# Moments of the convolution's LayerNorm: tiles summed singly, or joined in pairs first

**Trace summary.** One profiled execution on the slowest core, in us unless ns is written; L12 is line 12 of the kernel. 1 busy time (PEld: TensorE's weight loads), 2 busy tenths in 40 slices (PEclk: granted clock), 3 DMA queues, 4 the chain that ended last, 5 costly groups with the idle time before them and its releaser, 6 DMA issues.

```text
span 2671.7 us, 48186 instructions
## 1 busy us (share of the span) xinstructions
PE 2606.7 (98%) x17564; PEld 2563.2 (96%) x17564; DVE 1556.8 (58%) x2562; ACT 1128.9 (42%) x1858; POOL 334.5 (13%) x227
## 2 busy tenths in 40 slices
PE   8999899999999999999989989999999999999997
PEld 7999799999999999999979869999999999999997
DVE  7899666666644454444566746666665444444544
ACT  5555644444433343433354534444444333434333
POOL 5777101221000000000010000022210000000001
PEclk9999999999999999999989959999999999999998
DMA  8444244444544444454433213444445434444542
GB/s 279 139 153 141 87 153 137 150 149 147 174 150 135 141 143 154 144 183 151 140 131 110 95 32 126 142 149 146 144 150 174 151 123 148 151 150 148 174 151 83
DMA packets 115067, 382.44 MB, mean 143 GB/s; under 512 B 29472, under 2 KB 29856, under 8 KB 114720
## 3 DMA queue, kind: packets, MB, share of 16 engines
q1 hardware_dynamic: 95328, 373.20, 42.4%
q0 software_dynamic: 992, 6.25, 0.7%
q10 hardware_dynamic: 18688, 2.21, 0.6%
HBM read 375.32 MB, written 8.27 MB: 144 GB/s over the span
## 4 chain that ended last, share of the span: by engine, by line
PE 95%; DVE 2%; ACT 1%; DMA 1%; POOL 1%; issue 0%; ACTq 0%; SPq 0%; DVEq 0%; POOLq 0%
PE acc L438 30%; PE acc L440 30%; PE acc L439 29%; DMA w_raw<-in_w_in 1%; PE acc L464 1%; PE acc L465 1%; PE acc L466 1%; PE ot L734 0%; PE ot L736 0%; POOL w_lo L336 0%; PE pt L633 0%; PE pt L563 0%; PE st L529 0%; PE sc L623 0%; PE ot L532 0%
## 5 line engine op out<-in xcount | busy, mean ns | idle before, releaser
L438 PE MATMUL acc<-xh,w_hi 128*128 128x320 f32 (+1 forms) x3584 | 1116.2, 311 | 0.0
L440 PE MATMUL acc<-xh,w_lo 128*128 128x320 f32 (+1 forms) x3584 | 1111.6, 310 | 0.0
L439 PE MATMUL acc<-xl,w_hi 128*128 128x320 f32 (+1 forms) x3584 | 1108.8, 309 | 0.0
L754 ACT CAST w_hi<-w_raw 128x1024 fp32r<-128x1024 f32 (+1 forms) x648 | 700.3, 1113 | 554.0 <-PE acc L440 526.1
L1129 DVE TENSOR_TENSOR w_lo<-w_raw,w_hi 128x1024 fp32r<-128x1024 f32 (+1 forms) x585 | 744.7, 1306 | 152.0 <-ACT w_hi L754 152.0
L438 PEld LDWEIGHTS acc<-xh,w_hi 128*128 128x128 f32 x3584 | 674.6, 188 | 8.7 <-issue 7.4
L439 PEld LDWEIGHTS acc<-xl,w_hi 128*128 128x128 f32 x3584 | 675.7, 189 | 1.3
L440 PEld LDWEIGHTS acc<-xh,w_lo 128*128 128x128 f32 x3584 | 675.4, 188 | 0.0
L438 PE MATMUL acc<-hh,w_hi 128*128 128x320 f32 x1408 | 436.0, 310 | 0.0
L440 PE MATMUL acc<-hh,w_lo 128*128 128x320 f32 x1408 | 435.1, 309 | 0.0
L439 PE MATMUL acc<-hl,w_hi 128*128 128x320 f32 x1408 | 435.1, 309 | 0.0
(11 more groups left out here) (236 smaller groups left out, 2425.8 us busy)
## 6 DMA issues: line engine op xcount, KB each, us to landing
w_raw<-in_up SPq DMA_DIRECT2D x352, 512.0 KB, 3.9
w_raw<-in_down SPq DMA_DIRECT2D x128, 704.0 KB, 4.2
w_raw<-in_w_in SPq DMA_DIRECT2D x64, 512.0 KB, 4.8
w_raw<-in_w_out SPq DMA_DIRECT2D x32, 512.0 KB, 4.2
w_raw<-in_w_q SPq DMA_DIRECT2D x32, 512.0 KB, 4.4
w_raw<-in_w_o SPq DMA_DIRECT2D x32, 512.0 KB, 4.0
w_raw<-in_w_kv SPq DMA_DIRECT2D x8, 512.0 KB, 4.5
out_y<-xr SPq DMA_DIRECT2D x4, 640.0 KB, 3.0
```

Source lines behind the costliest of these rows:

```text
L438: pe.matmul(out, wh, hi[:, k, 0:cols], start=first, stop=False)
L439: pe.matmul(out, wh, lo[:, k, 0:cols], start=False, stop=False)
L440: mm = pe.matmul(out, wl, hi[:, k, 0:cols], start=False, stop=last)
L754: act.copy(w_hi[:, slot, 0:n], w_raw[:, slot, 0:n]).then_inc(hi_ready, 1)
```

**Old kernel.**

| | before |
|---|---|
| median of the runs, us | 2665.25 |
| the profiled execution, its own time and its span, us | 2673.51 and 2671.7 |
| TensorE matmul busy | 98% |
| VectorE, ScalarE, GpSimd busy | 58%, 42%, 13% |
| chain that ended last, TensorE's share | 95% |
| 150 to 165 us: TensorE, VectorE, ScalarE, GpSimd busy, us of 15 | 15.00, 13.86, 8.40, 11.92 |
| granted TensorE clock, 60 to 75 us | 0.89 |
| granted TensorE clock, each stretch of 15 us from 75 to 255 us | 1.00 |

**Computes.**

```python
def layer_norm(x, g, b):
    xf = x.astype(jnp.float32)
    mu = jnp.mean(xf, axis=-1, keepdims=True)
    var = jnp.mean(jnp.square(xf - mu), axis=-1, keepdims=True)
    y = (xf - mu) * lax.rsqrt(var + LN_EPS) * g.astype(jnp.float32) + b.astype(jnp.float32)
    return y.astype(x.dtype)

def conformer_conv(x, prev, w_in, b_in, w_dw, b_dw, g_n, b_n, w_out, b_out):
    a, gate = jnp.split(x @ w_in + b_in, 2, axis=-1)
    u = a * jax.nn.sigmoid(gate)
    u, new_prev = causal_dwconv(u, prev, w_dw, b_dw)
    u = jax.nn.silu(layer_norm(u, g_n, b_n))
    return u @ w_out + b_out, new_prev
```

**Patch.** Tiles 0 to 13 are joined in seven pairs. ScalarE squares the even tile into a new tile `sq_pair` and the odd one into `work`; GpSimd adds the two tiles into `y_pair` and the two squares into `sq_pair`; TensorE multiplies each of the two joined tiles once by the matrix of 1/2048 (`add_pair`). The first pair is added after the groups of tile 4, the others after the groups of tiles 5, 7, ... 15. Tiles 14 and 15 keep `add_moments`. The ring of products has 6 slots in place of 8, which gives the room for the two new tiles. New semaphores count the joins; their declarations are left out below.

```diff
--- before.py
+++ after.py
@@ -63,7 +63,7 @@
 EARLY_TAPS = 23
 LAST_TAPS = 16
 LAST_PRODS = CW - LAST_TAPS
-RING = 8
+RING = 6
 OWN_LO = 5
 CONV_SHIFTS = 3
 MASKED = 1e35
@@ -147,7 +147,9 @@
                 nc.sbuf_tensor("u_seg", [P, 2, NSEG, SEGW], F32) as u_seg, \
                 nc.sbuf_tensor("hist", [P, KD, NB, HIST], F32) as hist, \
                 nc.sbuf_tensor("conv_d", [P, T], F32) as conv_d, \
-                nc.sbuf_tensor("prods", [P, RING, T], F32) as prods:
+                nc.sbuf_tensor("prods", [P, RING, T], F32) as prods, \
+                nc.sbuf_tensor("y_pair", [P, T], F32) as y_pair, \
+                nc.sbuf_tensor("sq_pair", [P, T], F32) as sq_pair:
             pass
         with nc.sbuf_tensor("conv_l", [P, KD, T], F32R) as conv_l, \
                 nc.sbuf_tensor("conv_gap", [P, HIST + T + 2 * NSEG * SEGW], F32), \
@@ -353,8 +356,24 @@
                     pool.tensor_tensor(conv_y[:, i, :], prods[:, (POOL_TAPS * i + n) % RING, :],
                                        conv_y[:, i, :] if n else conv_d[:, :], ALU.add).then_inc(pool_taps, 1)
 
+            def join_sums(m):
+
+                if m:
+                    pool.wait_ge(square_added, m)
+                    pool.wait_ge(pool_taps, POOL_TAPS * (2 * m + 2))
+                else:
+                    pool.wait_ge(shifted, 2)
+                pool.tensor_tensor(y_pair[:, :], conv_y[:, 2 * m, :], conv_y[:, 2 * m + 1, :], ALU.add
+                                   ).then_inc(y_joined, 1)
+
+            def join_squares(m):
+
+                pool.wait_ge(squared, 2 * m + 2)
+                pool.tensor_tensor(sq_pair[:, :], sq_pair[:, :], work[:, 1, :], ALU.add).then_inc(sq_joined, 1)
+
             pool.wait_ge(lo_ready, OWN_LO)
             for i in range(KD):
+                m = 0 if i == 3 else i // 2 - 1 if i >= 4 and i % 2 == 0 else None
                 lo_next(i, 0, 1)
                 lo_next(i, 1, 0)
                 if i:
@@ -364,9 +383,13 @@
 
                     pool.dma_start(io["kc_out"], io["k_cache"][:, NQ:WINDOW, :]).then_inc(kv_saved, 16)
                     pool.dma_start(io["vc_out"], io["v_cache"][:, NQ:WINDOW, :]).then_inc(kv_saved, 16)
+                if m is not None:
+                    join_sums(m)
                 lo_next(i, 1, 1)
                 if i + 1 < KD:
                     lo_next(i + 1, 0, 0)
+                if m is not None:
+                    join_squares(m)
 
             def center(n, src):
 
@@ -523,14 +546,22 @@
             p = ph["w_in"]
 
             def add_moments(i):
-                first, last = isinstance(i, int) and i == 0, isinstance(i, int) and i == KD - 1
+                last = i == KD - 1
 
                 pe.wait_ge(squared, i + 1)
-                mm = pe.matmul(st[:, 0:T], ones_mean, conv_y[:, i, :], start=first, stop=last)
+                mm = pe.matmul(st[:, 0:T], ones_mean, conv_y[:, i, :], start=False, stop=last)
                 if last:
                     mm.then_inc(mean_ready, 1)
-                pe.matmul(ot[:, 0:T], ones_mean, work[:, 1, :], start=first, stop=last).then_inc(
+                pe.matmul(ot[:, 0:T], ones_mean, work[:, 1, :], start=False, stop=last).then_inc(
                     moments_ready if last else square_added, 1)
+
+            def add_pair(m):
+                first = isinstance(m, int) and m == 0
+
+                pe.wait_ge(y_joined, m + 1)
+                pe.matmul(st[:, 0:T], ones_mean, y_pair[:, :], start=first, stop=False)
+                pe.wait_ge(sq_joined, m + 1)
+                pe.matmul(ot[:, 0:T], ones_mean, sq_pair[:, :], start=first, stop=False).then_inc(square_added, 1)
 
             project_first_pair(p, xh, xl, RHS_X)
             project_group(p, 1, 0, xh, xl)
@@ -542,17 +573,18 @@
             pe.wait_ge(pool_taps, POOL_TAPS)
             pe.matmul(pt[0][:, 0:T], ones_tile, conv_y[:, 0, :], start=True, stop=True).then_inc(shift_ready, 1)
             project_chunk(p, 2, 1, 1, xh, xl)
-            project_group(p, 3, 0, xh, xl)
-            add_moments(0)
-            project_group(p, 3, 1, xh, xl)
-            project_group(p, 4, 0, xh, xl)
-            add_moments(1)
-            project_group(p, 4, 1, xh, xl)
-            add_moments(2)
-            with pe.Fori(5, KD) as ip:
+            for ip in range(3, 5):
                 project_group(p, ip, 0, xh, xl)
                 project_group(p, ip, 1, xh, xl)
-                add_moments(ip - 2)
+            add_pair(0)
+            project_group(p, 5, 0, xh, xl)
+            project_group(p, 5, 1, xh, xl)
+            add_pair(1)
+            with pe.Fori(3, KD // 2) as m:
+                for odd in range(2):
+                    project_group(p, 2 * m + odd, 0, xh, xl)
+                    project_group(p, 2 * m + odd, 1, xh, xl)
+                add_pair(m - 1)
 
 
             for n in range(LAST_PRODS):
@@ -830,10 +862,23 @@
                     act.wait_ge(shifted, CONV_SHIFTS)
                 else:
                     act.wait_ge(pool_taps, POOL_TAPS * (i + 1))
-                if i:
-
-                    act.wait_ge(square_added, i)
-                act.activation(work[:, 1, :], conv_y[:, i, :], ACT.Square).then_inc(squared, 1)
+                m = i // 2
+                if i >= KD - 2:
+
+                    act.wait_ge(sq_joined, KD // 2 - 1)
+                    act.wait_ge(square_added, KD // 2 - 1 + i - (KD - 2))
+                    dst = work[:, 1, :]
+                elif i % 2:
+
+                    if m:
+                        act.wait_ge(sq_joined, m)
+                    dst = work[:, 1, :]
+                else:
+
+                    if m:
+                        act.wait_ge(square_added, m)
+                    dst = sq_pair[:, :]
+                act.activation(dst, conv_y[:, i, :], ACT.Square).then_inc(squared, 1)
 
             def hi_next(i, par_, j):
                 if i + 1 < KD:
@@ -892,12 +937,15 @@
             act.wait_ge(rhs_ready, NBT)
             for i in range(KD):
                 glu(i)
-                if 3 <= i < KD - 1:
-                    conv_square(i - 1 - (i == 3))
-                    if i == 3:
-                        conv_square(2)
-                elif i == 2:
+                if i == 2:
                     conv_square(0)
+                elif i == 3:
+                    conv_square(1)
+                elif i == 4:
+                    conv_square(2)
+                    conv_square(3)
+                elif 5 <= i < KD - 1:
+                    conv_square(i - 1)
 
             act.activation(rstd[:, 0:1], const("eps"), ACT.Sqrt)
             conv_square(KD - 1)
```

More of the change, by code:

```diff
@@ L218, in trunk_kernel @@
         squared, square_added = sem("squared"), sem("square_added")
+        y_joined, sq_joined = sem("y_joined"), sem("sq_joined")
         sum_added, sq_added = sem("sum_added"), sem("sq_added")
```

**Outcome.** About level: a run takes 0.34% less time than it did.

The kernel with pairs took 2658.37 us (median of 14 runs, 2656.5 to 2661.51), the kernel before 2668.11 us beside it (14 runs, 2664.99 to 2671.7). The ratio is 0.9966, with a 95% interval of 0.9958 to 0.9973: 0.34% faster, 9.1 us of 2668.11 (7.2 to 11.2 by the interval; the two medians lie 9.7 us apart). The forecast had 2653.5 us against the 2665.25 us then known, a gain of 11.8 us, just above that interval. The time itself lies 4.9 us above the forecast, at the slow end of its range (seven of the 14 runs took more than 2658.5 us); 2.9 us of that is the kernel before, whose 14 runs beside the new kernel have a median of 2668.11 us where three runs had given 2665.25.

A forecast was written before the change was run, and what follows sets the result against it. TensorE was taken to set the pace. Gains of 7.5 (sums), 3.7 and 1.8 us (start) make 13.0; less 0.7 (tile 4) and 0.5 (ring), 11.8 us: 2653.5 us, between 2650.5 and 2658.5.

The forecast's parts named there:

- That TensorE sets the pace, before and after: Convolution stage: TensorE takes 15.17 us a tile before and 14.63 after, VectorE needs about 14.1.
- Seven double sums, 7.5 us: TensorE, tiles 0 to 13: seven pairs take away seven double sums of 1.08 us, a gain of 7.5 us.
- The start, 5.5 us: TensorE's first sum: 3.70 us standing until ScalarE squares tile 0, and about 1.8 us at the lower clock, both fall away.
- A stall around tile 4, 0.7 us: At tile 4, where GpSimd's extra addition leaves least room before TensorE wants the next chunk: 0.7 us lost.
- The shorter ring, a loss of 0.5 us: Last tile, ring of products with 6 slots in place of 8: 0.5 us lost.
- The rival named in the prediction: GpSimd late in every pair, TensorE stalling about 2 us each and losing clock: 2672 us; slower given 0.03.

**Why the predicted gain came out 2.7 us too large.**

The main cause of the measured gain is that TensorE, the engine that sets the pace in this stage, has seven double sums fewer (a tile and its square, each multiplied by the matrix of 1/2048). One fewer saves 1.11 us, seven save 7.8 us of the 9.1 us measured. Against a kernel before whose start had no stall (its cache copies moved away), the stage from the gate of tile 2 to that of tile 15 (the gate is VectorE's first step on a tile) became 7.89 us shorter, and a tile went from 15.17 to 14.61 us.

- **That TensorE sets the pace, before and after: right.** VectorE needs 14.06 us a tile and still waits 0.99 us at every second gate.
- **Seven double sums, 7.5 us: right in mechanism, a little small.** 7 x 1.08 is 7.56; two tiles with one double sum fewer became 1.11 us shorter (30.33 to 29.22 us), which makes 7.8.
- **The start, 5.5 us: mis-sized; this is the step that failed.** The 5.5 us were read from the one profiled execution of the kernel before, in which TensorE stood 3.70 us at its first sum and then ran some 1.8 us longer at the lower clock. Of that execution the reading is right: beside the one without a stall, its stage was 5.18 us longer. But a second profile of the same code shows 0.69 us of standing, and the kernel before with 6 slots in its ring of products 1.47 us; in neither did the granted clock leave 1.00 there, and their stages were 0.61 and 1.40 us longer. With the stall put back into the changed kernel it took 2659.97 us, 1.6 us more. The stall is as long as a chunk of weights is late: the chunk took 10.24, 7.26 and 8.04 us to land in these three executions. It travels beside two copies of the caches; in the one profiled execution with these copies moved, no wait was left, though the runs of that kernel were only 1.1 us faster (from 3.5 us faster to 1.3 us slower).
- **A stall around tile 4, 0.7 us: nearly right.** By their start times TensorE's next matmuls came 0.5 us late there, behind the low parts of a chunk from GpSimd. No later pair made it wait. The room was larger than predicted: in a steady tile of before GpSimd is done at 160.7 us, and TensorE was thought to want the chunk at 162.7, but starts on it at 163.47.
- **The shorter ring, a loss of 0.5 us: the loss is there, and another term hid it.** With 6 slots ScalarE's products in the last tile end 0.93 us later, and at the full clock the tile takes 13.75 us (6 slots and pairs) against 12.81 (8 slots): 0.94 us. But the prediction had no term for the clock in that tile: in three profiled executions with the old sums the granted clock fell there, and the tile took 14.45 us with either ring. So beside these the tile became 0.7 us shorter, not longer. The clock stayed at 1.00 in both executions with pairs, and also in the one with the old sums and the copies moved, so that the pairs kept it up is not shown; the cause is open.

Beside the second profile of before, the stage gained 8.50 us (198.37 against 189.87) and the last tile 0.7: 9.2 us, of which 7.9 are the sums, 0.6 the start and 0.7 the last tile. That the timed kernels differ by 9.1 us is in part luck: by the same account the gain is 7.0 us beside the execution without a stall, 10.0 beside the one with a ring of 6 and 13.8 beside the first profile, and what follows the convolution varies by 4.6 us from one execution to another. How often the timed runs have the long stall or the lower clock is not known.

The rival named in the prediction, that GpSimd comes late in every pair and the gain is lost, did not occur: TensorE waited for GpSimd once, 0.20 us. Its price was also added up wrongly: 14 us of waiting and as much again for the clock, against 13 us gained, end near 2680 us, not 2672.

There was a sign that could have been read in advance. The profiled execution of before took 2673.51 us, when the three timed runs lay between 2665.05 and 2668.25 us; later it proved longer than every one of 36 timed runs beside the other kernels (at most 2672.74 us). A profile some 8 us above the median holds time that the median does not have, and the stall at the start, single, behind a DMA and followed by a lower clock, was the first place to look for it: of the 6.2 us by which the second profile was shorter, 4.6 lie between the gates of tiles 2 and 15. Repeating costs inside the same profile (the sums, 13 times at 1.08 us) could be trusted; the single one could not.

**What to carry to other kernels.**

Where one engine runs without a gap, take work off that engine and count it by start-to-start times; work moved to another engine is nearly free as long as what it delays still comes in time (here 14 additions of 0.88 us on GpSimd delayed TensorE once, by half a microsecond). Before a single stall in a profile is counted as gain, compare the profiled execution's own time with the median of the timed ones: costs that repeat in every tile carry over, a single wait behind a transfer may be that execution's alone. A square or a sum that another engine is waiting for should not stand, in program order, behind work that waits for a DMA.

**What the runs showed of the hardware.**

- The landing of one chunk beside other transfers is not a fixed number. The 512 KB chunk for tile 4 landed 10.24 us after its issue in the first profile of before, 7.26 us in the second and 8.04 us with a ring of 6; ScalarE's wait for it was 3.49, 0.53 and 1.28 us in these, 1.12 and 1.69 us in the two with pairs: five executions with the two 960 KB cache copies under way. In the one without them there was no wait. The copies were issued by another engine than the weights. The Trainium skill ("DMA: Bandwidth & Descriptors", section "Issuing engines are not separate DMA queues") says that transfers end up on the same 16 DMA engines and interleave, whichever engine starts them; the executions here agree.
- The same wait did not always have the same effect on TensorE's clock. Ahead of the last tile's products TensorE stood 2.33 us in each execution. In three with the old sums the granted clock then fell, to 0.58 in a stretch of 3 us in the first profile (262.5 to 265.5 us) and to 0.50, the lower level of 1.2 GHz, in the second profile (257.5 to 260.5 us) and with a ring of 6 (258.5 to 261.5 us). With the copies moved and in both executions with pairs it stayed at 1.00 in that tile. It was worth 1.64 us there (14.45 against 12.81 us, both with 8 slots). What decides it, no run shows. At the start of the kernel the number of slow matmuls varies too: the unchanged kernel has 24 of 0.46 us or more before they shorten to about 0.31 us in its first profile, and 21 in its second (the granted clock is given as 1.00 there). The Trainium skill ("TensorE: Matmul & The Clock Gate", section "What's actually happening") says that the same kernel shows different numbers of slow matmuls at its start from run to run; these two traces agree.
